# Attention with full-height products and one DVE pass for bias and maximum

**Profile.** The page is one execution under the profiler, slowest core; times in us unless marked ns, Lnnn a source line. Parts: engine busy times, 40 slices in busy tenths (PEclk is TensorE's granted clock), DMA queues, the critical chain, the costliest instruction groups (busy, mean ns, idle before and its releaser), DMA issues.

```text
span 1722.6 us, 20367 instructions
## 1 busy us (share of the span) xinstructions
PE 1619.2 (94%) x8425; PEld 1359.3 (79%) x8426; DVE 1275.2 (74%) x1205; ACT 938.2 (54%) x821; POOL 98.5 (6%) x122
## 2 busy tenths in 40 slices
PE   5979879999989989999999999999999999999995
PEld 2459779999979668888888888888888878888884
DVE  7967444665345534888898898888888898898884
ACT  2022034433334433777776776776776776776772
POOL 2660010200010000000000000000000000000000
PEclk8986679999999558999999999999999999999997
DMA  1000045965454102699998999998999998999980
GB/s 65 7 19 1 8 178 215 207 235 187 176 176 154 74 2 74 266 366 368 348 359 315 348 362 364 351 361 311 352 362 365 342 362 321 352 356 366 356 350 27
DMA packets 61651, 422.26 MB, mean 245 GB/s; under 512 B 8142, under 2 KB 8294, under 8 KB 11505
## 3 DMA queue, kind: packets, MB, share of 16 engines
q1 hardware_dynamic: 58496, 411.03, 62.7%
q0 software_dynamic: 3056, 9.85, 2.9%
HBM read 413.97 MB, written 6.88 MB: 244 GB/s over the span
## 4 chain that ended last, share of the span: by engine, by line
PE 92%; DVE 5%; ACT 2%; issue 1%; DMA 1%; SPq 0%; DVEq 0%; ACTq 0%
PE ps L1413 24%; PE ps L1415 24%; PE ps L1414 24%; PE ps L1320 3%; PE ps L1391 2%; PE ps L1392 2%; PE ps L1649 1%; PE ps L1617 1%; PE ps L1302 1%; PE ps L1405 1%; DVE WL L988 1%; PE ps L1366 1%; PE ps L1496 1%; PE ps L1523 1%; PE ps L1341 1%
## 5 line engine op out<-in xcount | busy, mean ns | idle before, releaser
L988 DVE TENSOR_TENSOR WL<-raw,WH 128x2048 fp32r<-128x2048 f32 x387 | 885.2, 2291 | 205.4 <-ACT WH L522 197.1
L522 ACT CAST WH<-raw 128x2048 fp32r<-128x2048 f32 x387 | 738.4, 1910 | 195.3 <-PE ps L1415 191.3
L1413 PE MATMUL ps<-WH,XEH 128*128 128x512 f32 x896 | 357.2, 399 | 0.0
L1415 PE MATMUL ps<-WH,XEL 128*128 128x512 f32 x896 | 353.6, 395 | 0.0
L1414 PE MATMUL ps<-WL,XEH 128*128 128x512 f32 x896 | 353.1, 394 | 0.0
L1415 PEld LDWEIGHTS ps<-WH,XEL 128*128 128x128 f32 x896 | 167.7, 187 | 41.2
L1414 PEld LDWEIGHTS ps<-WL,XEH 128*128 128x128 f32 x896 | 167.9, 187 | 38.4
L1413 PEld LDWEIGHTS ps<-WH,XEH 128*128 128x128 f32 x896 | 167.9, 187 | 38.2
L1413 PE MATMUL ps<-WH,AFH 128*128 128x512 f32 x448 | 178.3, 398 | 1.8 <-DVE WL L988 1.8
L1415 PE MATMUL ps<-WH,AFL 128*128 128x512 f32 x448 | 176.8, 395 | 0.0
L1414 PE MATMUL ps<-WL,AFH 128*128 128x512 f32 x448 | 176.7, 394 | 0.0
(11 more groups left out here) (361 smaller groups left out, 1935.9 us busy)
## 6 DMA issues: line engine op xcount, KB each, us to landing
raw<-in_we SPq DMA_DIRECT2D x336, 1024.0 KB, 5.4
raw<-in_wd SPq DMA_DIRECT2D x51, 1024.0 KB, 4.9
bias_rows<-SC POOLq DMA_DIRECT2D x1, 3072.0 KB, 33.9
BIAS<-bias_rows POOLq DMA_DIRECT2D x16, 128.0 KB, 10.8
X<-in_xT SPq DMA_DIRECT2D x1, 1056.0 KB, 5.4
out_yT<-XN SPq DMA_DIRECT2D x2, 528.0 KB, 2.7
out_ks<-KCT POOLq DMA_DIRECT2D x1, 1024.0 KB, 7.8
out_vs<-VC POOLq DMA_DIRECT2D x1, 1024.0 KB, 9.7
```

Source lines behind the costliest of these rows:

```text
L522: a.copy(WH[tile[2] % SPLIT][:, :], raw[slot_][:, :]).then_inc(sem("hi_made"), 1)
L988: v.tensor_tensor(WL[tile[2] % SPLIT][:, :], raw[tile[2] % RING][:, :], hi_, ALU.subtract)\
L1413: t_.matmul(out, sh, mh, start=first, stop=False)
L1415: return t_.matmul(out, sl, mh, start=False, stop=last)
```

**Timings so far.**

| what | value |
|---|---|
| time, median of 3 (lowest to highest) | 1724.71 us (1724.2 to 1725.02) |
| span of the profiled execution | 1722.6 us |
| busy share of the span, PE / VectorE (DVE) / ScalarE (ACT) | 94% / 74% / 54% |
| share of PE in the chain that ended last | 92% |
| first score product starts | 557.1 us |
| wait of the first score product for the sample keys' last column (ACT, L595) | 2.8 us |
| granted clock of PE in 520 to 540 us (projections) | 1.00 |
| granted clock of PE in 605 to 630 us (attention) | 0.50 |

**Reference program.**

```python
s = einsum('nqgrd,nkgd->ngrqk', q, k) * ATTN_SCALE + bias      # 1/8, T5 bias per head
s = where(valid, s, NEG_INF)
m = maximum(max(s, axis=-1), sink)                             # learned sink per head
p = exp(s - m)
probs = p / (sum(p, axis=-1) + exp(sink - m))
o = einsum('ngrqk,nkgd->nqgrd', probs, v)
```

**Modification.** Keys go into KZ, per head parity with the other 64 partitions zero, so that a score product uses 128 rows. Values go into VZ with 64 zero columns on either side of each head, so that a value product fills 128 columns, and the two heads of a pair add up in one bank. The sample queries go into QS, zero-padded 32-column stationaries; the sample scores are then 16 products with 128 moving columns, made once as head 16 of the loop. The scale moves to the eviction of Q. Bias, negation and running minimum (of the negated scores, from the negated sink) are one pass, and the exponent takes scale -1. GpSimd clears the pads and fills QS.

```diff
+            g.memset(VZ[:, :, :], 0.0).then_inc(sem("pads_cleared"), 1)
...
+            for half in range(2):
...
+                        g.tensor_copy(QS[rows, :, bp, gp, at_:at_ + R],
+                                      QT[rows, R * gp:R * gp + R, TP + bp:NT:2].rearrange("p r j -> p j r"))\
...
+            for b in range(2):
+                rows = slice(64 * b, 64 * b + 64)
+                a.copy(KZ[rows, 2 * b:2 * b + 2, 0:TP], KT[rows, :, 0:TP]).then_inc(sem("kz_ready"), 1)
...
-                    a.copy(QT[:, 2 * (n - Q0) + i, :], ps[:, 2 * (n % 2) + i, 0:NT]).then_inc(sem("q_ready"), 1)
+                    a.activation(QT[:, 2 * (n - Q0) + i, :], ps[:, 2 * (n % 2) + i, 0:NT], ACT.Copy, scale=SCALE)\
...
-                    v.scalar_tensor_tensor(out=SC[:, b, 0:W], in0=ps[:, bank, 0:W], scalar=SCALE,
-                                           in1=BIAS[:, HEADS[h], W:2 * W], op0=ALU.mult, op1=ALU.add)\
...
-                    link(v.reduce_max(mx[:, b, 0:1], SC[:, b, 0:W], AX_X))
-                    dve.wait_ge(sem("s_read"), h + 1)
-                    link(v.reduce_max(mx[:, b, 1:2], SC[:, b, W:3 * W], AX_X))
-                    v.tensor_scalar(nm[:, b, :], mx[:, b, :], SINK[:, HEADS[h]:HEADS[h] + 1], -1.0, ALU.max, ALU.mult)\
...
+                for i, lo_, hi_, bias in parts:
+                    v.tensor_tensor_reduce(out=SC[:, b, lo_:hi_], in0=ps[:, bank, lo_:hi_], in1=bias, scale=-1.0,
+                                           scalar=first, op0=ALU.add, op1=ALU.min, accum_out=nm[:, b, i:i + 1])\
...
-                t_.matmul(ps[:, bank, 0:W], QT[rows, c, 0:W], kv[:, 0:W], start=True, stop=True)
-                t_.matmul(ps[:, bank, W:3 * W], QT[rows, c, W:TP], kv[:, 0:2 * W], start=True, stop=True)\
+                keys = KZ[:, 2 * b + c // 4, :]
+                t_.matmul(ps[:, bank, 0:W], QT[:, c, 0:W], keys[:, 0:W], start=True, stop=True)
+                t_.matmul(ps[:, bank, W:3 * W], QT[:, c, W:TP], keys[:, 0:2 * W], start=True, stop=True)\
...
-                out = ps[rows, 4 + c % 2, :]
-                vg = lambda t: VT[:, t, g * HD:(g + 1) * HD]
-                t_.matmul(out[:, 0:W], vg(0), PTT[:, b, 0:W], start=True, stop=True)
+                out = ps[:, 4 + c % 2, :]
+                from_ = (2 * g + 1 - b) * HD
+                vg = lambda t: VZ[:, t, from_:from_ + 2 * HD]
+                t_.matmul(out[:, 0:W], vg(0), PTT[:, b, 0:W], start=(b == 0), stop=(b == 1),
+                          skip_group_check=True)
...
-                for g2 in range(2):
-                    c0 = 64 * half_ + (2 * b + g2) * R
-                    mm = t_.matmul(ps[:, 7, c0:c0 + R], KCT[rows, b, g2, :],
-                                   QT[rows, 4 * g2:4 * g2 + 4, TP + b], start=True, stop=True)
...
+                for j in range(TS // 2):
+                    for k in range(4):
+                        mm = t_.matmul(ps[32 * j:32 * j + 32, S_BANK[NH % 3], 0:W], QS[:, j, k // 2, k % 2, :],
+                                       KCT[:, 2 * j + k // 2, k % 2, :], start=(k == 0), stop=(k == 3))
+                mm.then_inc(sem("s_made"), 1)
...
+            for h in range(NH + 1):
+                if h < NH:
+                    score(h)
+                else:
+                    score_decoded()
                 if h >= 3:
                     mix(h - 3)
-                if h:
-                    score_decoded(h - 1)
                 if h >= 2:
                     turn(h - 2)
```

More of the change, by code:

```diff
@@ L191, in build @@
         OTH, OTL = sb("OTH", [P, KC, NT], F32R), sb("OTL", [P, KC, NT], F32R)
+        VZ = sb("VZ", [P, 2, (2 * NKV + 1) * HD])
         inner.close()
@@ L203, in build @@
         SINKC = sb("SINKC", [P, 1])
+        NSINK = sb("NSINK", [P, NH])
+        NSINKC = sb("NSINKC", [P, 1])
         SC = sb("SC", [P, 3, 384])
-        mx = sb("mx", [P, 3, 2])
         nm = sb("nm", [P, 3, 2])
@@ L211, in build @@
         brow, oneh = SC[0:NH, 0, :], SC[0:NBUCK + 1, 1, :]
-        STS = SG[:, 0, 0:P]
+        QS = SG[:, :, :].rearrange("p a n -> p (a n)")[:, 0:512]\
+            .rearrange("p (j b g m) -> p j b g m", j=TS // 2, b=2, g=2)
+        KZ = TMP
         attn.close()
@@ L415, in _ @@
             pool.dma_start(VC[0:W - 1, :, :], vc[1:W]).then_inc(sem("cache_loaded"), 16)
-            pool.wait_ge(sem("v_ready"), 3)
+            g.memset(VZ[:, :, :], 0.0).then_inc(sem("pads_cleared"), 1)
+            g.memset(SG[:, :, :], 0.0).then_inc(sem("pads_cleared"), 1)
+            pool.wait_ge(used, KV0 + 2)
+            for b in range(2):
+                pool.wait_ge(sem("pads_cleared"), 2 + b)
+                g.memset(KZ[64 - 64 * b:128 - 64 * b, 2 * b:2 * b + 2, 0:TP], 0.0).then_inc(sem("pads_cleared"), 1)
+            pool.wait_ge(sem("v_ready"), 4)
             pool.dma_start(VC[W - 1:W, :, :], VT[P - TS:P, 2, :]).then_inc(sem("new_v_loaded"), 16)
@@ L425, in _ @@
             pool.dma_start(vs_out, VC[:, :, :]).then_inc(sem("kv_stored"), 16)
-            pool.wait_ge(sem("s_read"), NH + 1)
+            pool.wait_ge(sem("q_ready"), 8)
+            pool.wait_ge(sem("pads_cleared"), 4)
+            for half in range(2):
+                rows = slice(64 * half, 64 * half + 64)
+                if half:
+                    pool.wait_ge(sem("qs_ready"), 4)
+                for bp in range(2):
+                    for gp in range(2):
+                        at_ = 16 * bp + 8 * gp + R * half
+                        g.tensor_copy(QS[rows, :, bp, gp, at_:at_ + R],
+                                      QT[rows, R * gp:R * gp + R, TP + bp:NT:2].rearrange("p r j -> p j r"))\
+                            .then_inc(sem("qs_ready"), 1)
+            pool.wait_ge(sem("scored"), 2 * NH + 1)
             g.memset(WRP[:, :, :], 0.0).then_inc(sem("router_cleared"), 1)
@@ L583, in _ @@
             act.wait_ge(used, KV0 + 2)
+            act.wait_ge(sem("pads_cleared"), 1)
             for t in range(3):
                 rows = slice(0, P) if t < 2 else slice(96, P)
-                a.copy(VT[rows, t, :], ps[rows, 4 + t, 0:NKV * HD]).then_inc(sem("v_ready"), 1)
+                if t:
+                    a.copy(VT[rows, t, :], ps[rows, 4 + t, 0:NKV * HD]).then_inc(sem("v_ready"), 1)
+                if t < 2:
+                    a.copy(VZ[:, t, HD:].rearrange("p (g z d) -> p g z d", z=2, d=HD)[:, :, 0],
+                           ps[:, 4 + t, 0:NKV * HD].rearrange("p (g d) -> p g d", d=HD)).then_inc(sem("v_ready"), 1)
             hi(dense(KV0 + 1 + SPLIT))
+            act.wait_ge(sem("k_ready"), 2)
+            for b in range(2):
+                rows = slice(64 * b, 64 * b + 64)
+                a.copy(KZ[rows, 2 * b:2 * b + 2, 0:TP], KT[rows, :, 0:TP]).then_inc(sem("kz_ready"), 1)
             for n in range(Q0, O0):
@@ L590, in _ @@
                 for i in range(2):
-                    a.copy(QT[:, 2 * (n - Q0) + i, :], ps[:, 2 * (n % 2) + i, 0:NT]).then_inc(sem("q_ready"), 1)
+                    a.activation(QT[:, 2 * (n - Q0) + i, :], ps[:, 2 * (n % 2) + i, 0:NT], ACT.Copy, scale=SCALE)\
+                        .then_inc(sem("q_ready"), 1)
                 hi(dense(n + SPLIT))
@@ L598, in exps @@
                 b = h % 3
-                act.wait_ge(sem("shift_ready"), h + 1)
-                a.activation(SC[:, b, 0:W], SC[:, b, 0:W], ACT.Exp, bias=nm[:, b, 0:1],
+                act.wait_ge(sem("scored"), 2 * h + 1)
+                a.activation(SC[:, b, 0:W], SC[:, b, 0:W], ACT.Exp, bias=nm[:, b, 0:1], scale=-1.0,
                              accum_out=sm[:, b, 0:1]).then_inc(sem("exp_ready"), 1)
                 if h < NH:
-                    a.activation(SC[:, b, W:3 * W], SC[:, b, W:3 * W], ACT.Exp, bias=nm[:, b, 1:2],
+                    act.wait_ge(sem("scored"), 2 * h + 2)
+                    a.activation(SC[:, b, W:3 * W], SC[:, b, W:3 * W], ACT.Exp, bias=nm[:, b, 1:2], scale=-1.0,
                                  accum_out=sm[:, b, 1:2]).then_inc(sem("exp_ready"), 1)
@@ L622, in turned_out @@
                 a.copy(PTT[:, h % 2, 0:n], ps[:, 2 + h % 2, 0:n]).then_inc(sem("pt_ready"), 1)
-            for h in range(NH):
+            for h in range(NH + 1):
                 exps(h)
@@ L629, in _ @@
                     turned_out(h - 2)
-            second_block(NH - 1)
-            turned_out(NH - 2)
-            exps(NH)
             turned_out(NH - 1)
@@ L1034, in _ @@
             dve.wait_ge(sem("bias_loaded"), 16 * (NH + TS))
+            link(v.tensor_scalar(NSINK[:, :], SINK[:, :], -1.0, None, ALU.mult))
+            link(v.tensor_scalar(NSINKC[:, :], SINKC[:, :], -1.0, None, ALU.mult))
             def scores(h):
@@ L1042, in scores @@
                 if h < NH:
-                    v.scalar_tensor_tensor(out=SC[:, b, 0:W], in0=ps[:, bank, 0:W], scalar=SCALE,
-                                           in1=BIAS[:, HEADS[h], W:2 * W], op0=ALU.mult, op1=ALU.add)\
[L1045 to L1049, removed]
-                    link(v.reduce_max(mx[:, b, 0:1], SC[:, b, 0:W], AX_X))
```

(70 more changed lines are left out.)

**After the run.** Faster: a run takes 2.5% less time than it did.

The change takes the kernel from 1724.87 us to 1682.09 us (medians of 4 runs each), ratio 0.975, 95% interval 0.9736 to 0.9764: 42.8 us less. The profiled execution spans 1678.5 us, 44.1 less than before.

A forecast was written before the change was run, and what follows sets the result against it. With the clock risen, ACT and handovers bound the loop: sixteen heads 42 instead of 77 us; with 3.5 for sample scores and a shorter tail, the stage falls 88 to 57, gain 31. Predicted 1695 us, range 1687 to 1713.

The forecast's parts named there:

- the handovers between the engines in the loop: Attention loop, clock risen: with ACT at 2.0 us a head, the handovers bring a head to about 2.6 us.
- the sample scores with the end of the attention: After the loop: 3.5 us for sample scores, and about 4 us saved of 15 with idle PE before the output projection.
- The clock would rise, at two in three: Attention loop: wide, full-height products raise the clock, stage gain 31 us, two in three; with clock unchanged, gain about 14: 1711.
- With the clock low, a head costs PE about 3.9 us: Follow-up expectation for the loop at clock 0.5: PE sets a head at about 3.9 us, kernel about 1711 us.
- ACT and the handovers then set 2.6 us a head, 42 us for sixteen: Attention loop, clock risen: PE needs about 2 us a head, ACT 2.0; with handovers 2.6, sixteen heads 42 instead of 77.
- Sample scores 3.5 us, and 11 us from them to the output projection: End of attention: sample scores made once cost 3.5 us; the 15 us idle-PE tail shortens by about 4.
- The risk: Fused DVE pass runs several times longer than those replaced: DVE sets 5.2 us a head, 6 us more, 1731; slower 0.04.
- The stage: Attention: falls from 88 to about 57 us if the clock rises, a gain of 31 us.
- The earlier first score: Tail estimate: the earlier first score was to save 2 us more, beside about 4 from the sample head inside the loop.

The follow-up runs named there:

- the first run: Changed kernel with half-height keys (64 rows) and half-width values (64 columns) back in the products, pads written but not read: 1705.01 us, ratio 0.9886.

**Why the prediction was wrong.**

The prediction said faster, 1695 us in 1687 to 1713; measured was 1682.09, below the range. The direction and the rise of the clock were forecast. Two terms of its sum were too large: the handovers between the engines in the loop, and the sample scores with the end of the attention.

**The main cause of the gain is TensorE's clock, and the full height of the score products raised it: 21 of the 42.8 us.** In the loop of the kernel before, the granted clock, a share of full speed, was 0.50 (580 to 605 us), in the changed kernel 1.00 (570 to 600 us). With 64-row score products put back into the changed kernel, all else kept, the clock stayed at 0.50 and the kernel took 1703.1 us: half of the gain was gone. In that run PE was busy in 5.00 of 5.00 us at 0.50, in the changed kernel in 4.48 of 5.00 at 1.00: the busier loop was the one with the lower clock, so the busy share of the profile does not tell the clock.

**The other half is there with the loop at the low clock, too.** With 64-row score products and 64-column value products both put back, the loop ran at 0.50, and the kernel took 1705.0 us, 18.5 less than the kernel before beside it. By its chain a head took 3.88 us instead of 4.83, as the sample products are out of the loop: 16 x 0.95 = 15 us. From the sample scores to the output projection it took 10.6 us instead of 15.2; there the clock had risen to 1.00. These two parts were read from traces; neither was changed by itself.

**The clock would rise, at two in three: right.** The reason given, half-height and half-width products that leave half of the array empty (64*128 and 128*64 in the trace of before, where the SSM products show 128*128), was half right. With half-width values put back alone the kernel took 1681.3 us at a clock of 1.00, so the padded values bring nothing that can be measured. The rows cited for the width of the products, 128 columns at 0.96 and 40 at 0.50, were also less clear than the prediction had them: in the stretch at 0.96 products of 40 columns took 7.7 us beside 8.2 for those of 128.

**With the clock low, a head costs PE about 3.9 us, as the expectation of the first run has it: right.** It is what rows 2 leave without the sample products, 4.83 - 0.94. With both halves put back it was 3.88 us at 0.50, and PE held the whole chain. The time was 1705.0 us, not 1711: the sum had 7 us for the sample products, 16 at 0.43 (what a value product of 128 columns took in the chain before: 0.43 us, L1509 x2 at 595.81), and 11 for what follows them, and the two took 10.6 us together. No run shows the 7 us, as the clock rose there.

**ACT and the handovers then set 2.6 us a head, 42 us for sixteen: the step that failed first.** Measured was 2.18. ACT's own part was right: it was busy in 4.48 of 5.00 us, 1.95 us a head, and the forecast had 2.0; PE, forecast at about 2, was busy for the same 4.48. The handovers, put at 0.6 us a head, cost 0.23. At the higher clock PE no longer sets the loop; the chain goes round PE, DVE and ACT, in 4.36 us for two heads. What counts there is how long each engine holds that round, and the prediction did not go through it. It gave the fused DVE pass no price as a gain, only as a risk. The risk did not come: the two parts of the pass take 0.35 and 0.48 us on average, the five operations that they replace 1.63 together in the kernel before. The pass holds the round for 0.37 us, the five old operations for 1.62: with the old ones put back a head took 2.79 us and the kernel 1691.4 us, inside the predicted range. In the kernel before, PE held the chain of the loop, and these operations did not stand on it.

**Sample scores 3.5 us, and 11 us from them to the output projection: the other step that failed.** On the chain of the changed kernel the sample scores took 2.4 us, and the output projection started 7.8 us after their end. The granted clock there was 1.00 (590 to 600 us), in the kernel before 0.50 (630 to 640 us); how much of the gain at this place is the clock's was not separated.

**What the two make.** The stage was forecast to fall to 57 us; counted from the old start of the first score, 557.1 us, it took 45.1. The loop, at 16 x (2.6 - 2.18) = 6.7 us, and the end, at 15 - 10.2 = 4.8, are 11.5 of these 12 us. The earlier first score, 2.65 us, brings almost nothing by itself: DVE's first pass over scores started at 558.86 instead of 559.07 us, since DVE was splitting a weight tile until then.

**The range left no room below.** Its upper part was for a clock that stays low or falls at times. That gaps let it fall was the author's guess, for which the prediction cites no row. With PE idle in 0.52 of 5.00 us the loop stayed at 1.00 (580 to 585 us). It was low only at the beginning, 0.50 in 560 to 565 us, after PE had been idle for 5.37 us, and no run tests whether that was the cause; behind the attention it was 0.81 in 600 to 605 us.

**The parts nearly add.** Padding alone in the kernel before gave 1704.2 us (19 us of gain), everything but the padding in the products 1705.0 (18 us), both 1682.1 (43 us against before). The 5 us that are missing from the sum are not far beyond the spread, as the runs with padding alone lie between 1698.95 and 1707.61 us. They fit the reading that the fused pass counts only once PE no longer holds the chain; the fused pass alone in the kernel before was not run, so this is not shown.

**What to carry to other kernels.**

Where PE is busy all the time and the granted clock is 0.50, look at the height of the products before counting columns: zero rows that bring the contraction to 128 add no columns, and here they brought the clock to 1.00 and saved 21 us. Once the limiting engine is made faster, follow one round of the loop through all engines; an operation on an engine that is often idle may lie on that round, and shortening it then pays per head (here 9.3 us for sixteen). Padding each operand is a separate question: here the keys' paid, the values' did not.

**What the runs showed of the hardware.**

- A loop of fp32 products in which the 64-row ones alternate with 128-row ones and transposes was granted 0.50 with PE busy 5.00 of 5.00 us (half-height keys alone, 605 to 610 us); with all of them at 128 rows, zeros in half of the rows of the keys, it was granted 1.00 with PE busy 4.48 of 5.00 (the changed kernel, 580 to 585 us).
- The stationary's width did not show: value products with 64 columns ran at 1.00 in the same loop (580 to 585 us), 1681.3 us against 1682.1.
- The 4-column sample products, 64 rows high, did not hold the clock down by themselves: with the padded keys and values alone in the kernel before they stayed in the loop, 0.54 us of 3.10 a head, and it ran at 1.00 (580 to 585 us).
- Which property of a product the clock goes by is not settled further. In the SSM stage of the kernel before, mostly full-height products of 40 columns (L1391, L1392) ran at 0.50 in 200 to 220 us, PE busy 18.96 of 20 us; the same shape (L1341) in turn with full-height products of 128 columns (L1366) ran at 0.96 in 160 to 180 us, PE busy 19.22 of 20 us.
